# The end of a transformer layer pair: last blocks of the down projection finished bank by bank, post-norm in another order

## The chip, the cores and the metric

The kernel runs on one core of a Trainium2 chip. The metric is the device time of one execution, in microseconds. The core has TensorE (matmuls), VectorE, ScalarE and GpSimd for elementwise work and SyncE, which here issues DMAs. Each engine has its own instruction stream and runs it in order; they meet at semaphores.

## The reference, cut to what matters

Two layers run one after the other over 256 rows of width 2048, all in fp32. The second ends with a feed-forward block and its post-norm:

```python
def rmsnorm(x, g):
    y = xf * lax.rsqrt(jnp.mean(xf * xf, axis=-1, keepdims=True) + EPS)
    return (y * g.astype(jnp.float32)).astype(x.dtype)

ff = conv_ffn(h, w_up, conv_w, conv_b, w_down)   # (gelu(gate) * val) @ w_down, 5632 x 2048
r = r + rmsnorm(ff, ffn_post_g)                  # the last line; r[:, 16:] is the output
```

So each row of the output is r + ff * root * g, where the root belongs to the row (one over the square root of the mean square of that row of ff) and g to the column.

## The kernel before, in words

Every fp32 matmul is made of three: each operand is split in a high and a low part, and low*high, high*low and high*high are added up in PSUM (lines 1212 to 1214 for the down projection). Weights arrive by DMA in pieces of 128x1024 into four slots (SyncE, line 511). ScalarE writes the high part of a piece (line 1261), VectorE the low part (line 1766), which it announces with `lo_ready`; TensorE frees a slot with `used`.

The down projection runs over 11 panels `i` of 8 pieces `j`. A panel covers 512 of the 5632 inner channels: `kk = j // 2` is one of its four groups of 128 channels, `half = j % 2` one half of the 2048 output columns. The output is kept in all eight PSUM banks over the whole projection: bank n = 4*t + c holds the rows of block t (0 or 1, 128 rows each) and the columns 512*c to 512*c + 511. The four banks of block 0 are called `acc`, those of block 1 `psum_x` and `psum_y`. For a piece, TensorE does three matmuls for each of two banks of each block. In the last panel the pieces 4 to 7 are gone through twice: first for block 0, all four pieces, then for block 1. `down_done` is raised behind each of the two, so four banks are announced at once.

The epilogue (ScalarE lines 1739 to 1750, VectorE lines 2257 to 2276, GpSimd lines 765 to 768, SyncE lines 612 to 619) runs for t = 0 and then t = 1. ScalarE squares the four banks and collects the sum of each row (`ss8`, semaphore `fin_ss`). VectorE adds the four sums and scales them (lines 2262, 2263, `fin_v`). ScalarE makes the first guess of the root by Ln and Exp and squares it (lines 1748 to 1750, `fin_ls`). VectorE does one Newton step (lines 2266 to 2268). Then VectorE takes one bank after the other: PSUM times root times gain row `g_row` to `y_out` (recorded as line 1760, a helper, with `acc`, `psum_x` or `psum_y` as input). On even banks VectorE adds the residual `r_rows` itself (line 2276, `y_even`), on odd banks GpSimd does (line 767, `y_odd`). SyncE waits for the banks in order 0 to 7 and stores each with one DMA of 256 KB (line 617).

Of the kernel before, what the change touches and what calls it, by code (L numbers as in the profile page):

```python
# [24 lines left out]
ALU = mybir.AluOpType  # L25
ACT = mybir.ActivationFunctionType
AX = mybir.AxisListType

P = 128
D = 2048  # L30
DC = D // P
SEQ = 256
# [17 lines left out]
SLOTS = 4  # L50
# [134 lines left out]
def memory(nc, ctx, A):  # L185

    M = Memory()
    M.nc, M.A = nc, A
    base = 16512
    at = {"o": base}  # L190
# [142 lines left out]
    def sem(name):  # L333
        return ctx.enter_context(nc.semaphore(name))
# [83 lines left out]
    M.chain_a = sem("chain_a")  # L418
    M.chain_p = sem("chain_p")
    M.score_zero = sem("score_zero")  # L420
    M.y_even = sem("y_even")
    M.v2_ready = sem("v2_ready")
    M.y_odd = sem("y_odd")
    M.masks_done = sem("masks_done")
# [29 lines left out]
    down = A["w_ffn_down_2"].rearrange("(i k p) (h c) -> i k h p c", k=4, p=P, h=2)  # L454
# [49 lines left out]
def sp_program(M, sp):  # L504
# [29 lines left out]
    for g in range(4):  # L534
        for k in range(DC):
            n = DC * g + k
            s = n % ADA_SLOTS
# [56 lines left out]
    with sp.Fori(0, up.n // 2) as i:  # L594
        for part in range(2):
            for j in range(up.J):
                s = j % SLOTS
# [7 lines left out]
    down = job["down"]  # L605
    with sp.Fori(0, down.n) as i:
        for j in range(down.J):
            s = j % SLOTS
# [2 lines left out]

    out = A["out"].rearrange("a (t p) d -> p (a t) d", p=P)
    y = M.y[:, :].rearrange("p (t d) -> p t d", t=2)
    for n in range(8):
        t, c = n // 4, n % 4
        sp.wait_ge(M.y_even if n % 2 == 0 else M.y_odd, n // 2 + 1)
        sp.dma_start(out[:, t, c * PANEL:(c + 1) * PANEL], y[:, t, c * PANEL:(c + 1) * PANEL]
                     ).then_inc(M.stored, 16)
    sp.wait_ge(M.stored, 8 * 16)
# [2 lines left out]
def pool_program(M, pool):  # L622

    job = M.job
    ch = Chain(pool, M.chain_p)
# [10 lines left out]
    for t in range(2):  # L636
        part = M.dist[:, t * P:t * P + (t + 1) * P]
        n = (t + 1) * P
# [17 lines left out]
    for half in range(2):  # L656
        part = M.dup[:, half * IDX_DIM:(half + 1) * IDX_DIM]
# [39 lines left out]
    for t, (c0, n, rows) in enumerate(((0, 144, P), (144, ROWS, P), (416, ROWS, 2))):  # L697
        part = M.mask2[0:rows, c0:c0 + n]
# [26 lines left out]
    for g in range(4):  # L725
# [4 lines left out]
        else:  # L730
            first = 2 ** (g + 1) - 2
# [4 lines left out]
        part = dst[:, 2 * g:2 * g + 2, LIVE0:ROWS]  # L736
        if w > LIVE0 + 1:
# [4 lines left out]
        ins = pool.tensor_tensor(u[:, 2 * g:2 * g + 2, LIVE0:ROWS], part,  # L742
                                 u[:, 2 * g:2 * g + 2, LIVE0:ROWS], ALU.subtract)
# [5 lines left out]
    with pool.Fori(0, 4) as i:  # L749
        for m in range(4):  # L750
            pool.wait_ge(M.acc_free[m], job["pool_o"].free0[m] + i + 1)
            part = M.G[:, ds((4 * i + m) * LIVE, LIVE)]
# [9 lines left out]
        pool.tensor_tensor(M.F[:, ds(i * 4 * SEQ, 4 * SEQ)], M.gg[:, :], M.vt[:, :], ALU.mult  # L762
                           ).then_inc(M.F_ready, 1)

    for n in range(1, 8, 2):
        pool.wait_ge(M.y_part, n + 1)
        pool.tensor_tensor(M.y[:, n * 512:(n + 1) * 512], M.y[:, n * 512:(n + 1) * 512],
                           M.r_rows[:, n * 512:(n + 1) * 512], ALU.add).then_inc(M.y_odd, 1)


def pe_program(M, pe):
# [55 lines left out]
    for k in range(DC):  # L827
        out = M.acc[k % 4]
# [3 lines left out]
        for t in range(2):  # L832
            ins = transpose(out[:, META + t * P:META + (t + 1) * P], M.x_rows[:, t * D + k * P:t * D + (k + 1) * P])
# [286 lines left out]
    for j in range(4):  # L1120
        pe.wait_ge(M.lo_ready[j], w.raw0 + 1)
        pe.wait_ge(M.act_ready, M.mk["pool_w"] + 2 * (j + 1))
        for e in range(2):
            b_ = (2 * j + e) % 4
            pe.wait_ge(M.acc_free[b_], w.free0[b_] + j // 2)
            for k in range(2):
                a_hi, a_lo = w.rhs(2 * j + k)
                w_hi = M.hi[j][:, k * 256 + e * P:k * 256 + (e + 1) * P]
                w_lo = M.lo[j][:, k * 256 + e * P:k * 256 + (e + 1) * P]
                out = M.acc[b_][:, 0:LIVE]  # L1130
                pe.matmul(out, w_lo, a_hi, start=k == 0, stop=False)
                pe.matmul(out, w_hi, a_lo, start=False, stop=False)
                ins = pe.matmul(out, w_hi, a_hi, start=False, stop=k == 1)
# [55 lines left out]
    down = job["down"]  # L1189
    banks = [M.acc, M.val]  # L1190

    def down_panel(i, first=False, last=False):
        steps = [(j, (0, 1)) for j in range(down.J)]
        if last:
            steps = steps[:4] + [(j, (t,)) for t in range(2) for j in range(4, 8)]
        for j, rows in steps:
            s, kk, half = j % SLOTS, j // 2, j % 2
            pe.wait_ge(M.lo_ready[s], down.raw0 + down.turn(i, j) + 1)
            pe.wait_ge(M.dl_ready, 4 * i + kk + 1)
            for t in rows:  # L1200
                for e in range(2):
                    cb = 2 * half + e
                    out = banks[t][cb][:, 0:512]
                    start, stop = first and kk == 0, last and kk == 3
                    if start and t == 0:
                        pe.wait_ge(M.acc_free[cb], down.free0[cb])
                    if start and t == 1:
                        pe.wait_ge(M.val_free[cb], up.n // 2)
                    at = kk * SEQ + t * P
                    d_hi, d_lo = M.d_hi[:, at:at + P], M.d_lo[:, at:at + P]  # L1210
                    w_hi, w_lo = M.hi[s][:, e * 512:(e + 1) * 512], M.lo[s][:, e * 512:(e + 1) * 512]
                    pe.matmul(out, d_lo, w_hi, start=start, stop=False)  # L1212
                    pe.matmul(out, d_hi, w_lo, start=False, stop=False)  # L1213
                    ins = pe.matmul(out, d_hi, w_hi, start=False, stop=stop)  # L1214
            if last and j == down.J - 1:
                ins.then_inc(M.down_done, 1)
            elif rows != (0,):
                ins.then_inc(M.used[s], 1)

    down_panel(0, first=True)  # L1220
    with pe.Fori(0, down.n - 2) as i:
# [12 lines left out]
def act_program(M, act):  # L1234

    A, job = M.A, M.job
    ch = Chain(act, M.chain_a)
# [408 lines left out]
    up, down = job["up"], job["down"]  # L1646
# [90 lines left out]


    table(TABLE_LN_EXP)
    for t in range(2):  # L1740
        act.wait_ge(M.down_done, t + 1)
        for c in range(4):
            n = 4 * t + c
            ins = act.activation(M.F[:, n * 512:(n + 1) * 512], (M.acc, M.val)[t][c][:, 0:512], ACT.Square,
                                 accum_out=M.ss8[:, n:n + 1])
        ins.then_inc(M.fin_ss, 1)
        act.wait_ge(M.fin_v, t + 1)
        ch.step(act.activation(M.rsf[:, 2 + t:3 + t], M.rsf[:, t:t + 1], ACT.Ln))
        ch.step(act.activation(M.rsf[:, 2 + t:3 + t], M.rsf[:, 2 + t:3 + t], ACT.Exp, scale=-0.5))
        act.activation(M.rsf[:, 4 + t:5 + t], M.rsf[:, 2 + t:3 + t], ACT.Square).then_inc(M.fin_ls, 1)  # L1750


def dve_program(M, dve):

    job = M.job
    ch = Chain(dve, M.chain_v)
    store = M.store

    def stt(out, in0, scalar, in1, op0, op1):
        return dve.scalar_tensor_tensor(out, in0, scalar, in1, op0, op1)  # L1760
# [495 lines left out]

    dve.wait_ge(M.g_in, 16)
    dve.wait_ge(M.rr_done, 8)
    for t in range(2):
        v, y1, y2, tmp = (M.rsf[:, 2 * k + t:2 * k + t + 1] for k in range(4))  # L2260
        dve.wait_ge(M.fin_ss, t + 1)
        ch.step(dve.tensor_reduce(v, M.ss8[:, 4 * t:4 * t + 4], AX.X, ALU.add))
        dve.tensor_scalar(v, v, 1.0 / D, EPS, ALU.mult, ALU.add).then_inc(M.fin_v, 1)
        dve.wait_ge(M.fin_v, t + 1)
        dve.wait_ge(M.fin_ls, t + 1)
        ch.step(dve.tensor_tensor(tmp, v, y2, ALU.mult))
        ch.step(dve.tensor_scalar(tmp, tmp, -0.5, 1.5, ALU.mult, ALU.add))
        ch.step(dve.tensor_tensor(y1, y1, tmp, ALU.mult))
        for c in range(4):
            n = 4 * t + c  # L2270
            part = M.y[:, n * 512:(n + 1) * 512]
            stt(part, (M.acc, M.val)[t][c][:, 0:512], y1, M.g_row[:, c * 512:(c + 1) * 512], ALU.mult, ALU.mult
                ).then_inc(M.y_part, 1)
            if n % 2 == 0:
                dve.wait_ge(M.y_part, n + 1)
                dve.tensor_tensor(part, part, M.r_rows[:, n * 512:(n + 1) * 512], ALU.add).then_inc(M.y_even, 1)


def build(nc, A):
# [48 lines left out]
```

## Time and profile before

| What | us |
|---|---|
| median of 3 timed runs | 2081.86 |
| lowest, highest of them | 2078.61, 2082.34 |
| profiled execution, own time | 2076.07 |
| its span in the trace | 2074.2 |
| TensorE busy | 2028.6 |
| VectorE busy | 1286.7 |
| ScalarE busy | 989.6 |
| GpSimd busy | 139.1 |

The profile comes from one execution, recorded by the hardware. Times within it count from the start of its span; the own time of the execution holds 1.87 us more than the span. An engine's busy time is that of its instructions; matmuls overlap, so that each lasts longer than the distance to the next. The views used below are the page's table of engines, the timeline (every instruction with its start and duration), the view of one line, and the groups of instructions of one form.

### The profile page before, as it was taken

What the parts mean: (1) busy time and instruction counts of PE and PEld (TensorE: products, weight loads), DVE (VectorE), ACT (ScalarE), POOL (GpSimd) and SP (SyncE); (2) the same over time, 40 slices, a digit from 0 to 9 for tenths busy, and PEclk for the clock granted to TensorE, in tenths of its full rate; (3) what the DMA queues carried; (4) which work ended last, traced back from release to release, by engine and by line L of the source; (5) the groups of instructions that cost most, each with busy time, mean ns of one, the idle gap of its engine ahead of it and who ended that gap; (6) DMA issues with size and microseconds to landing.
All of it is one profiled execution on the core that took longest, in us unless ns stands there. A gap on an engine that the chain in (4) does not pass through costs nothing.

```text
span 2074.2 us, 39555 instructions
## 1 busy us (share of the span) xinstructions
PE 2028.6 (98%) x15344; PEld 1928.6 (93%) x15344; DVE 1286.7 (62%) x1642; ACT 989.6 (48%) x1430; POOL 139.1 (7%) x149
## 2 busy tenths in 40 slices
PE   6899999999999999999999999999999999999997
PEld 4899999999999999989889999999999999988885
DVE  6867885775666544444447663676776676665555
ACT  3135555555645544444444544654544445444443
POOL 0000000000002000000004111000010000000000
PEclk8689999999999999999999999999999999999999
DMA  9966665575555566555444655366556555655553
GB/s 358 383 225 230 246 202 160 167 274 158 151 184 174 168 177 173 163 147 145 139 136 152 200 186 182 103 192 187 179 172 194 190 172 182 211 197 190 191 192 122
DMA packets 188097, 391.66 MB, mean 189 GB/s; under 512 B 11955, under 2 KB 17632, under 8 KB 185568
## 3 DMA queue, kind: packets, MB, share of 16 engines
q1 hardware_dynamic: 186992, 388.03, 58.7%
q10 hardware_dynamic: 1024, 2.51, 0.4%
q8 instruction: 56, 0.92, 0.2%
q14 instruction: 25, 0.20, 0.0%
HBM read 388.39 MB, written 2.10 MB: 188 GB/s over the span
## 4 chain that ended last, share of the span: by engine, by line
PE 93%; DVE 3%; DMA 2%; issue 1%; ACT 1%; SPq 1%; POOLq 0%; POOL 0%; DVEq 0%; ACTq 0%
PE acc L801 21%; PE acc L802 20%; PE acc L803 20%; DMA ada_w<-in_w_ada 2%; PE psum_y L803 2%; PE psum_x L801 2%; PE psum_y L801 2%; PE psum_x L802 2%; PE psum_x L803 2%; PE psum_y L802 2%; PE acc L1213 2%; PE acc L1212 2%; PE acc L1214 2%; DVE ada_acc L1760 1%; PE psum_x L1213 1%; PE psum_y L1213 1%
## 5 line engine op out<-in xcount | busy, mean ns | idle before, releaser
L1766 DVE TENSOR_TENSOR w_lo<-raw,w_hi 128x1024 fp32r<-128x1024 f32 (+1 forms) x644 | 810.0, 1271 | 640.0 <-ACT w_hi L1261 637.1
L1261 ACT ACTIVATE w_hi<-raw 128x1024 fp32r<-128x1024 f32 (+1 forms) x644 | 672.0, 1050 | 806.7 <-PE acc L803 531.8
L801 PE MATMUL acc<-act_hi,w_lo 128*128 128x258 f32 (+2 forms) x3424 | 976.1, 285 | 3.0 <-ACT store L1367 1.4
L802 PE MATMUL acc<-act_lo,w_hi 128*128 128x258 f32 (+2 forms) x3424 | 965.3, 282 | 0.0
L803 PE MATMUL acc<-act_hi,w_hi 128*128 128x258 f32 (+2 forms) x3424 | 964.8, 282 | 0.0
L801 PEld LDWEIGHTS acc<-act_hi,w_lo 128*128 128x128 f32 x3424 | 648.4, 189 | 13.6 <-issue 11.8
L802 PEld LDWEIGHTS acc<-act_lo,w_hi 128*128 128x128 f32 x3424 | 647.6, 189 | 0.8 <-issue 0.5
L803 PEld LDWEIGHTS acc<-act_hi,w_hi 128*128 128x128 f32 x3424 | 647.4, 189 | 0.0
L801 PE MATMUL psum_x<-act_hi,w_lo 128*128 128x258 f32 x352 | 99.3, 282 | 0.0
L803 PE MATMUL psum_y<-act_hi,w_hi 128*128 128x258 f32 x352 | 99.1, 282 | 0.0
L802 PE MATMUL psum_x<-act_lo,w_hi 128*128 128x258 f32 x352 | 99.1, 282 | 0.0
L801 PE MATMUL psum_y<-act_hi,w_lo 128*128 128x258 f32 x352 | 99.1, 281 | 0.0
L802 PE MATMUL psum_y<-act_lo,w_hi 128*128 128x258 f32 x352 | 99.1, 281 | 0.0
L803 PE MATMUL psum_x<-act_hi,w_hi 128*128 128x258 f32 x352 | 99.0, 281 | 0.0
L762 POOL TENSOR_TENSOR ffn_act<-gelu_gate,conv_val 128x1024 f32 x11 | 35.2, 3204 | 516.2 <-DVE conv_val L1760 516.2
L1213 PE MATMUL acc<-w_lo,down_hi 128*128 128x512 f32 x176 | 69.4, 394 | 0.0
L1212 PE MATMUL acc<-w_hi,down_lo 128*128 128x512 f32 x176 | 69.0, 392 | 0.0
L1214 PE MATMUL acc<-w_hi,down_hi 128*128 128x512 f32 x176 | 68.3, 388 | 0.0
L1760 DVE SCALAR_TENSOR_TENSOR ada_acc<-ada_w,silu_c,ada_acc 128x1024 f32<-128x1024 f32 x48 | 61.6, 1284 | 10.7 <-DMA ada_w<-in_w_ada 7.9
L802 PEld LDWEIGHTS psum_x<-act_lo,w_hi 128*128 128x128 f32 x352 | 66.3, 188 | 0.0
L801 PEld LDWEIGHTS psum_x<-act_hi,w_lo 128*128 128x128 f32 x352 | 66.3, 188 | 0.0
L803 PEld LDWEIGHTS psum_y<-act_hi,w_hi 128*128 128x128 f32 x352 | 66.3, 188 | 0.0
(302 smaller groups left out, 2292.2 us busy)
## 6 DMA issues: line engine op xcount, KB each, us to landing
raw<-in_w_in SPq DMA_DIRECT2D x272, 512.0 KB, 3.7
raw<-in_w_ffn_up SPq DMA_DIRECT2D x176, 512.0 KB, 4.5
raw<-in_w_ffn_down SPq DMA_DIRECT2D x88, 512.0 KB, 3.5
ada_w<-in_w_ada SPq DMA_DIRECT2D x64, 512.0 KB, 9.5
raw<-in_w_out SPq DMA_DIRECT2D x64, 512.0 KB, 4.1
ada_x<-in_w_ada SPq DMA_DIRECT2D x16, 1024.0 KB, 5.8
raw<-in_w_attn_o SPq DMA_DIRECT2D x16, 512.0 KB, 3.6
raw<-in_w_pool_o SPq DMA_DIRECT2D x16, 512.0 KB, 4.7
```

The lines of the kernel that those rows point to most:

```text
L762: pool.tensor_tensor(M.F[:, ds(i * 4 * SEQ, 4 * SEQ)], M.gg[:, :], M.vt[:, :], ALU.mult).then_inc(M.F_ready, 1)
L801: pe.matmul(out, w_lo, a_hi, start=c == 0, stop=False)
L802: pe.matmul(out, w_hi, a_lo, start=False, stop=False)
L803: ins = pe.matmul(out, w_hi, a_hi, start=False, stop=last)
L1212: pe.matmul(out, d_lo, w_hi, start=start, stop=False)
L1213: pe.matmul(out, d_hi, w_lo, start=False, stop=False)
L1214: ins = pe.matmul(out, d_hi, w_hi, start=False, stop=stop)
L1261: act.activation(M.hi[s][:, 0:job.width], M.raw[s][:, 0:job.width], ACT.Copy).then_inc(M.hi_ready[s], 1)
L1760: return dve.scalar_tensor_tensor(out, in0, scalar, in1, op0, op1)
L1766: dve.tensor_tensor(M.lo[s][:, 0:job.width], M.raw[s][:, 0:job.width], M.hi[s][:, 0:job.width].bitcast(FP32), ALU.subtract).then_inc(M.lo_ ...
```

## The change

In the last panel the pieces 0 to 3 stay as they are. The pieces 4 to 7 are no longer gone through piece by piece, but bank by bank: for block 0 and then block 1, for each of the four banks, the six matmuls of kk = 2 and kk = 3. `down_done` is raised once per bank.

ScalarE squares a bank as soon as it is announced and raises `fin_ss` for each. VectorE multiplies a bank by the gain row right after its squares are taken, without the root (`times_gain`, `y_part`). When the root is there (`fin_rs`), one operation per bank is left: on banks 0, 2, 4, 6 and 7 VectorE multiplies `y_out` by the root and adds the residual in one instruction (`added`, `y_added`); on banks 1, 3 and 5 ScalarE multiplies by the root (`times_root`, `y_scaled`) and GpSimd adds the residual (`y_odd`). SyncE stores in the order 0, 1, 2, 3, 4, 6, 5, 7. The order on ScalarE and VectorE is written out by hand.

```diff
@@ -611,9 +613,13 @@
 
     out = A["out"].rearrange("a (t p) d -> p (a t) d", p=P)
     y = M.y[:, :].rearrange("p (t d) -> p t d", t=2)
-    for n in range(8):
+    vector, pool = (0, 2, 4, 6, 7), (1, 3, 5)
+    for n in (0, 1, 2, 3, 4, 6, 5, 7):
         t, c = n // 4, n % 4
-        sp.wait_ge(M.y_even if n % 2 == 0 else M.y_odd, n // 2 + 1)
+        if n in vector:
+            sp.wait_ge(M.y_added, vector.index(n) + 1)
+        else:
+            sp.wait_ge(M.y_odd, pool.index(n) + 1)
         sp.dma_start(out[:, t, c * PANEL:(c + 1) * PANEL], y[:, t, c * PANEL:(c + 1) * PANEL]
                      ).then_inc(M.stored, 16)
     sp.wait_ge(M.stored, 8 * 16)
@@ -762,8 +768,8 @@
         pool.tensor_tensor(M.F[:, ds(i * 4 * SEQ, 4 * SEQ)], M.gg[:, :], M.vt[:, :], ALU.mult
                            ).then_inc(M.F_ready, 1)
 
-    for n in range(1, 8, 2):
-        pool.wait_ge(M.y_part, n + 1)
+    for i, n in enumerate((1, 3, 5)):
+        pool.wait_ge(M.y_scaled, i + 1)
         pool.tensor_tensor(M.y[:, n * 512:(n + 1) * 512], M.y[:, n * 512:(n + 1) * 512],
                            M.r_rows[:, n * 512:(n + 1) * 512], ALU.add).then_inc(M.y_odd, 1)
 
@@ -1191,9 +1197,7 @@
 
     def down_panel(i, first=False, last=False):
         steps = [(j, (0, 1)) for j in range(down.J)]
-        if last:
-            steps = steps[:4] + [(j, (t,)) for t in range(2) for j in range(4, 8)]
-        for j, rows in steps:
+        for j, rows in steps[:4] if last else steps:
             s, kk, half = j % SLOTS, j // 2, j % 2
             pe.wait_ge(M.lo_ready[s], down.raw0 + down.turn(i, j) + 1)
             pe.wait_ge(M.dl_ready, 4 * i + kk + 1)
@@ -1201,7 +1205,7 @@
                 for e in range(2):
                     cb = 2 * half + e
                     out = banks[t][cb][:, 0:512]
-                    start, stop = first and kk == 0, last and kk == 3
+                    start = first and kk == 0
                     if start and t == 0:
                         pe.wait_ge(M.acc_free[cb], down.free0[cb])
                     if start and t == 1:
@@ -1211,11 +1215,26 @@
                     w_hi, w_lo = M.hi[s][:, e * 512:(e + 1) * 512], M.lo[s][:, e * 512:(e + 1) * 512]
                     pe.matmul(out, d_lo, w_hi, start=start, stop=False)
                     pe.matmul(out, d_hi, w_lo, start=False, stop=False)
-                    ins = pe.matmul(out, d_hi, w_hi, start=False, stop=stop)
-            if last and j == down.J - 1:
+                    ins = pe.matmul(out, d_hi, w_hi, start=False, stop=False)
+            ins.then_inc(M.used[s], 1)
+        if not last:
+            return
+        for t in range(2):
+            for cb in range(4):
+                half, e = cb // 2, cb % 2
+                out = banks[t][cb][:, 0:512]
+                for kk in (2, 3):
+                    j = 2 * kk + half
+                    s = j % SLOTS
+                    pe.wait_ge(M.lo_ready[s], down.raw0 + down.turn(i, j) + 1)
+                    pe.wait_ge(M.dl_ready, 4 * i + kk + 1)
+                    at = kk * SEQ + t * P
+                    d_hi, d_lo = M.d_hi[:, at:at + P], M.d_lo[:, at:at + P]
+                    w_hi, w_lo = M.hi[s][:, e * 512:(e + 1) * 512], M.lo[s][:, e * 512:(e + 1) * 512]
+                    pe.matmul(out, d_lo, w_hi, start=False, stop=False)
+                    pe.matmul(out, d_hi, w_lo, start=False, stop=False)
+                    ins = pe.matmul(out, d_hi, w_hi, start=False, stop=kk == 3)
                 ins.then_inc(M.down_done, 1)
-            elif rows != (0,):
-                ins.then_inc(M.used[s], 1)
 
     down_panel(0, first=True)
     with pe.Fori(0, down.n - 2) as i:
@@ -1737,17 +1756,38 @@
 
 
     table(TABLE_LN_EXP)
-    for t in range(2):
-        act.wait_ge(M.down_done, t + 1)
-        for c in range(4):
-            n = 4 * t + c
-            ins = act.activation(M.F[:, n * 512:(n + 1) * 512], (M.acc, M.val)[t][c][:, 0:512], ACT.Square,
-                                 accum_out=M.ss8[:, n:n + 1])
+
+    def square_sums(n):
+        t, c = n // 4, n % 4
+        act.wait_ge(M.down_done, n + 1)
+        ins = act.activation(M.F[:, n * 512:(n + 1) * 512], (M.acc, M.val)[t][c][:, 0:512], ACT.Square,
+                             accum_out=M.ss8[:, n:n + 1])
         ins.then_inc(M.fin_ss, 1)
+
+    def root(t):
         act.wait_ge(M.fin_v, t + 1)
         ch.step(act.activation(M.rsf[:, 2 + t:3 + t], M.rsf[:, t:t + 1], ACT.Ln))
         ch.step(act.activation(M.rsf[:, 2 + t:3 + t], M.rsf[:, 2 + t:3 + t], ACT.Exp, scale=-0.5))
         act.activation(M.rsf[:, 4 + t:5 + t], M.rsf[:, 2 + t:3 + t], ACT.Square).then_inc(M.fin_ls, 1)
+
+    def times_root(n):
+        t = n // 4
+        act.wait_ge(M.y_part, n + 1)
+        act.wait_ge(M.fin_rs, t + 1)
+        act.activation(M.y[:, n * 512:(n + 1) * 512], M.y[:, n * 512:(n + 1) * 512], ACT.Copy,
+                       scale=M.rsf[:, 2 + t:3 + t]).then_inc(M.y_scaled, 1)
+
+    for n in range(4):
+        square_sums(n)
+    root(0)
+    square_sums(4)
+    times_root(1)
+    square_sums(5)
+    times_root(3)
+    square_sums(6)
+    square_sums(7)
+    root(1)
+    times_root(5)
 
 
 def dve_program(M, dve):
@@ -2256,24 +2296,50 @@
 
     dve.wait_ge(M.g_in, 16)
     dve.wait_ge(M.rr_done, 8)
-    for t in range(2):
-        v, y1, y2, tmp = (M.rsf[:, 2 * k + t:2 * k + t + 1] for k in range(4))
-        dve.wait_ge(M.fin_ss, t + 1)
+
+    def times_gain(n):
+        t, c = n // 4, n % 4
+        dve.wait_ge(M.fin_ss, n + 1)
+        dve.tensor_tensor(M.y[:, n * 512:(n + 1) * 512], (M.acc, M.val)[t][c][:, 0:512],
+                          M.g_row[:, c * 512:(c + 1) * 512], ALU.mult).then_inc(M.y_part, 1)
+
+    def mean_square(t):
+        v = M.rsf[:, t:t + 1]
+        dve.wait_ge(M.fin_ss, 4 * t + 4)
         ch.step(dve.tensor_reduce(v, M.ss8[:, 4 * t:4 * t + 4], AX.X, ALU.add))
         dve.tensor_scalar(v, v, 1.0 / D, EPS, ALU.mult, ALU.add).then_inc(M.fin_v, 1)
+
+    def root(t):
+        v, y1, y2, tmp = (M.rsf[:, 2 * k + t:2 * k + t + 1] for k in range(4))
         dve.wait_ge(M.fin_v, t + 1)
         dve.wait_ge(M.fin_ls, t + 1)
         ch.step(dve.tensor_tensor(tmp, v, y2, ALU.mult))
         ch.step(dve.tensor_scalar(tmp, tmp, -0.5, 1.5, ALU.mult, ALU.add))
-        ch.step(dve.tensor_tensor(y1, y1, tmp, ALU.mult))
-        for c in range(4):
-            n = 4 * t + c
-            part = M.y[:, n * 512:(n + 1) * 512]
-            stt(part, (M.acc, M.val)[t][c][:, 0:512], y1, M.g_row[:, c * 512:(c + 1) * 512], ALU.mult, ALU.mult
-                ).then_inc(M.y_part, 1)
-            if n % 2 == 0:
-                dve.wait_ge(M.y_part, n + 1)
-                dve.tensor_tensor(part, part, M.r_rows[:, n * 512:(n + 1) * 512], ALU.add).then_inc(M.y_even, 1)
+        dve.tensor_tensor(y1, y1, tmp, ALU.mult).then_inc(M.fin_rs, 1)
+
+    def added(n):
+        t = n // 4
+        part = M.y[:, n * 512:(n + 1) * 512]
+        dve.wait_ge(M.fin_rs, t + 1)
+        dve.wait_ge(M.y_part, n + 1)
+        stt(part, part, M.rsf[:, 2 + t:3 + t], M.r_rows[:, n * 512:(n + 1) * 512], ALU.mult, ALU.add
+            ).then_inc(M.y_added, 1)
+
+    for n in range(3):
+        times_gain(n)
+    mean_square(0)
+    times_gain(3)
+    root(0)
+    times_gain(4)
+    added(0)
+    times_gain(5)
+    added(2)
+    times_gain(6)
+    mean_square(1)
+    times_gain(7)
+    root(1)
+    for n in (4, 6, 7):
+        added(n)
 
 
 def build(nc, A):
```

## Rows read from the trace of the kernel before

**Rows 1.** The page, busy us (share of the span) and instructions of each engine.

```profile
PE 2028.6 (98%) x15344; PEld 1928.6 (93%) x15344; DVE 1286.7 (62%) x1642; ACT 989.6 (48%) x1430; POOL 139.1 (7%) x149
```

**Rows 2.** Timeline of TensorE: start us, duration us, engine, line, operation, tiles.

```profile
2049.30 0.39 PE L1212 MATMUL acc<-w_hi,down_lo 128*128 128x512 f32 x1
...
2060.06 0.39 PE L1214 MATMUL psum_y<-w_hi,down_hi 128*128 128x512 f32 x1
```

**Rows 3.** Timeline of ScalarE from the last splits on (brackets: idle time before, releaser).

```profile
2050.57 1.28 ACT L1241 ACT_TABLE_LOAD   x1
2054.99 0.60 ACT L1744 ACTIVATE ffn_act<-acc 128x512 f32<-128x512 f32 x1 [3.13 <-PE acc L1214]
...
2057.19 0.22 ACT L1744 ACTIVATION_READ_ACCUMULATOR ffn_act<-acc 128x1 f32 x1
2057.93 0.20 ACT L1748 ACTIVATE final_stats<-final_stats 128x1 f32<-128x1 f32 x1 [0.52 <-DVE final_stats L2263]
...
2058.40 0.20 ACT L1750 ACTIVATE final_stats<-final_stats 128x1 f32<-128x1 f32 x1
2060.48 0.60 ACT L1744 ACTIVATE ffn_act<-psum_x 128x512 f32<-128x512 f32 x1 [1.88 <-PE psum_y L1214]
2060.97 0.19 ACT L1744 ACTIVATION_READ_ACCUMULATOR ffn_act<-psum_x 128x1 f32 x1
```

**Rows 4.** Timeline of VectorE, the last splits and the epilogue.

```profile
2047.90 1.23 DVE L1766 TENSOR_TENSOR w_lo<-raw,w_hi 128x1024 fp32r<-128x1024 f32 x1 [1.19 <-ACT w_hi L1261]
2050.59 1.23 DVE L1766 TENSOR_TENSOR w_lo<-raw,w_hi 128x1024 fp32r<-128x1024 f32 x1 [1.46 <-ACT w_hi L1261]
2057.55 0.16 DVE L2262 TENSOR_REDUCE final_stats<-sumsq_parts 128x1 f32<-128x4 f32 x1 [5.74 <-ACT ffn_act L1744]
...
2059.28 0.75 DVE L1760 SCALAR_TENSOR_TENSOR y_out<-acc,final_stats,post_gain_rows 128x512 f32<-128x512 f32 x1
2060.07 0.69 DVE L2276 TENSOR_TENSOR y_out<-y_out,r_rows 128x512 f32<-128x512 f32 x1
...
2062.12 1.20 DVE L2276 TENSOR_TENSOR y_out<-y_out,r_rows 128x512 f32<-128x512 f32 x1
2063.24 0.74 DVE L1760 SCALAR_TENSOR_TENSOR y_out<-acc,final_stats,post_gain_rows 128x512 f32<-128x512 f32 x1
2063.90 0.14 DVE L2262 TENSOR_REDUCE final_stats<-sumsq_parts 128x1 f32<-128x4 f32 x1
...
2065.04 0.30 DVE L2266 TENSOR_TENSOR final_stats<-final_stats 128x1 f32<-128x1 f32 x1 [0.81 <-ACT final_stats L1750]
...
2065.75 0.75 DVE L1760 SCALAR_TENSOR_TENSOR y_out<-psum_x,final_stats,post_gain_rows 128x512 f32<-128x512 f32 x1
```

**Rows 5.** Timeline of GpSimd in the epilogue, the first two of its four adds.

```profile
2061.50 1.27 POOL L767 TENSOR_TENSOR y_out<-y_out,r_rows 128x512 f32<-128x512 f32 x1 [233.82 <-DVE y_out L1760]
2064.06 1.26 POOL L767 TENSOR_TENSOR y_out<-y_out,r_rows 128x512 f32<-128x512 f32 x1 [1.29 <-DVE y_out L1760]
```

**Rows 6.** The last store's issue, and the line view of the eight stores.

```profile
2071.81 0.33 SPq L617 DMA_DIRECT2D out<-y_out  x1
...
DMA to landing us min/median/max: 2.0/2.1/2.2
```

**Rows 7.** Timeline of the up projection: one product by GpSimd, one VectorE split.

```profile
1505.10 3.20 POOL L762 TENSOR_TENSOR ffn_act<-gelu_gate,conv_val 128x1024 f32 x1 [42.51 <-DVE conv_val L1760]
1505.96 3.42 DVE L1766 TENSOR_TENSOR w_lo<-raw,w_hi 128x1024 fp32r<-128x1024 f32 x1
```

**Rows 8.** ScalarE's groups by form: busy us, mean ns, idle before.

```profile
L1729 ACT ACTIVATE down_hi<-ffn_act 128x256 fp32r x40 | 16.0, 400 | 0.0
L1261 ACT ACTIVATE w_hi<-raw 128x512 fp32r<-128x512 f32 x12 | 7.4, 626 | 16.1 <-PE acc L803 16.1
L1664 ACT ACTIVATE act_hi<-rT,cols 128x258 fp32r<-128x258 f32 x16 | 7.3, 502 | 8.5 <-DVE rT L2191 8.5
```

More of the change, by code:

```diff
@@ L420, in memory @@
     M.score_zero = sem("score_zero")
-    M.y_even = sem("y_even")
+    M.y_added = sem("y_added")
+    M.y_scaled = sem("y_scaled")
+    M.fin_rs = sem("fin_rs")
     M.v2_ready = sem("v2_ready")
```

## The prediction, made before the result was known

> **What bounds the kernel now.** First the share of busy time: TensorE is busy 98% of the span [rows 1], so up to its last matmul nothing but matmuls counts. Then the end of the timeline, engine by engine. Matmuls start every 0.229 us; the 48 of the two row blocks that are finished apart run from 2049.30 to 2060.06 + 0.39 = 2060.45 [rows 2]. Behind that stand 13.8 us of epilogue up to 2074.2. The change touches only the order of those 48 matmuls and this epilogue, so its worth is read from there.
>
> The path through the epilogue before: the last block lands at 2060.45, ScalarE squares four banks at a pitch of 0.57 (from 2054.99 to the last read at 2057.19 in the first block; from 2060.48, so to 2062.9, in the second), but VectorE is still busy with the first block: its last multiply starts at 2063.24, so the second reduction starts at 2063.90, 1.0 us after its input was there [rows 3, 4]. From the reduction to a usable root the first block needed 2057.55 to 2059.28, 1.73 us (0.03 of it hand-over) [rows 4]; the second has it at 2065.75. Then VectorE passes over four banks (four multiplies of 0.75 from PSUM, two adds), and two adds of 1.26 are GpSimd's [rows 4, 5]. The last store is issued at 2071.81, 6.06 us after the root, and lands 2.1 us later; 0.3 more closes the span [rows 6].
>
> **Two engines, one lock.** VectorE's add of a bank takes 0.69 alone, but 1.20 at 2062.12, where GpSimd runs from 2061.50 to 2062.77: the add ends 0.55 after GpSimd does. A 128x1 multiply at 2065.04 takes 0.30 instead of 0.16 and ends with GpSimd's operation, at 2065.33 [rows 4, 5]. The multiply at 2063.24 reads PSUM and one SBUF tile and, like the other multiplies from PSUM, keeps its 0.75. So an operation with two SBUF inputs waits for GpSimd to finish. It goes the other way too: at 1505.10 GpSimd takes 3.20 for 1024 elements, where twice its 1.26 for 512 is 2.5, with a VectorE split ahead of it; and the next split takes 3.42 instead of 1.23 and ends 1.08 after GpSimd [rows 5, 7]. I read there: whoever holds goes first, and then the one that is waiting.
>
> **The change, part by part.**
>
> (1) Matmuls bank by bank. Same 48 matmuls, none added. The first bank now needs the piece in slot 2 after 3 matmuls (2049.30 + 0.69 = 2049.99, before after 12) and the piece in slot 3 after 15 (2052.73, before after 18). They are split by 2047.90 + 1.23 = 2049.13 and 2050.59 + 1.23 = 2051.82 [rows 4]: cover of 0.86 and 0.91 us, cost 0. Without the cover each microsecond that a piece is later goes into TensorE's end and into the time. The sixteen extra waits of TensorE's queue are on semaphores long set. No DMA is moved in front of another; SyncE has issued the weights well before. Gain: banks are ready every 6 x 0.229 = 1.37 us, at 2050.83, 2052.20, 2053.57, 2054.95, 2056.33, 2057.70, 2059.07 and 2060.45 instead of four at 2054.95 and four at 2060.45.
>
> (2) Squares and root of block 0. The table load ends at 2051.85, squares 0 to 3 start at 2051.9, 2052.5, 2053.6, 2054.99; the fourth has read its sum 0.68 later, at 2055.67 (2054.99 to 2055.67 as at 2060.48 plus 0.49 plus 0.19) [rows 3]. VectorE reacts after 0.14 (2057.19 + 0.22 to 2057.55) [rows 3, 4]. Its gain multiplies 0 to 2 (now tensor by tensor from PSUM, 0.74 as the nearest row) lie beside. Reduction at 2055.82, ScalarE's Ln, Exp, Square 2056.2 to 2056.87, root usable at 2057.52, 1.76 before. Gain multiply 3 lies in the wait for ScalarE.
>
> (3) Block 1 is what decides; it cannot end before 2060.45. ScalarE squares bank 4 from 2056.89 to 2057.57, then scales bank 1. A copy of 512 elements costs 0.63, of 256 0.40, and the form with a 128x1 multiplier 0.50 for 258 [rows 8], so 0.63 + 0.10 = 0.73 (bounds 0.63 and 0.80): 2057.55 to 2058.28. Square 5 ends at 2058.9, scale 3 at 2059.5, square 6 at 2060.1, square 7 starts at 2060.49 and ends at 2061.17. ScalarE is thus in time.
> VectorE: gain multiply 4 from 2057.71 to 2058.45 and then the fused add of bank 0. This is scalar times tensor plus tensor, both in SBUF; no such operation of 512 elements stands in the trace. Bounds 0.69 (the add) and 0.75 (the fused form from PSUM) [rows 4]; I take 0.75 at a pitch of 0.67, and that it waits for GpSimd as the adds do. It wants to start at 2058.38; GpSimd's add of bank 1 wants to start at 2058.28 + 0.05 = 2058.33. A hair's breadth, and whoever is first holds the other up.
> I take GpSimd first. Bank 1 is added 2058.33 to 2059.59, fused add 0 ends 2060.15, GpSimd's bank 3 has waited for it and runs 2060.15 to 2061.41. Gain multiply 5 (no lock) to 2060.8, fused add 2 wants 2060.73 and ends 2061.96, gain multiply 6 to 2062.6, the reduction at 2062.55. Its input was there at 2061.31, so VectorE is again 1.2 late. Plus 1.70: root of block 1 at 2064.25. That is 1.5 earlier than 2065.75.
>
> (4) After the root. Fused adds 4, 6 and 7 start at +0.03. Scale 5 on ScalarE takes 0.04 + 0.73, GpSimd wants to start at +0.82; fused add 6 started at +0.70 and holds until +1.41; GpSimd runs to +2.67; fused add 7 waits and ends 0.55 later, at +3.22. Store 7 is issued at +3.25 = 2067.5. Before it was +6.06: 2.8 gained. Stores 5 and 7 follow each other by 0.55; issues take 0.33 and land in 2.1, so one doesn't push the other.
>
> Sum: 2071.81 - 2067.5 = 4.3 us. Span 2074.2 - 4.3 = 2069.9, own time of the profiled execution 2076.07 - 4.3 = 2071.8. The three timed runs have a median of 2081.86, 5.8 above the profiled execution, and lie 3.7 apart; the epilogue holds nothing that would be stretched with them, so I take the same 4.3 off: 2077.6.
>
> **A rule beside the rows.** The rows show the wait only for tensor-tensor operations; whether the fused form with two SBUF inputs waits too is not seen. The Trainium skill, SBUF — State Buffer, section "Who interferes with whom", says that any VectorE instruction with two SBUF inputs contends with a GpSimd instruction that reads SBUF, that the one that started first has the port for its whole length and that the other fully blocks; this speaks against the change, which makes all five of VectorE's last operations such ones, with GpSimd's beside them. By the rule the sum is the 4.3 above; if only the forms of the rows waited, it would be the 6.6 of rival B.
>
> **Rivals.**
> A. VectorE is first at 2058.4. Fused add 0 ends 2059.1, GpSimd's bank 1 2060.4, fused add 2 2060.9, gain multiply 6 2061.6, reduction 2061.5, root 2063.2, last store 2066.45: gain 5.4, time 2076.5. For it: the margin of 0.05 us. Against it: GpSimd comes first in my sum.
> B. The fused adds don't wait. The reduction starts when its input is there, 2061.33, root 2063.03, GpSimd's bank 5 ends last at +2.08, store 7 behind it at +2.2: 2065.2, gain 6.6, time 2075.3. Against it: no operation with two SBUF inputs in rows 4 passes beside GpSimd.
> C. GpSimd holds on to the lock between banks 1 and 3. Fused add 0 then ends at 2061.4, gain 5 2062.1, add 2 2062.7, reduction 2063.3, root 2065.0, last store 2068.25: gain 3.6, time 2078.3. Against it: the split that got its turn before GpSimd did [rows 7]. The same size has a case where hand-overs to GpSimd or scale 5 are 0.5 to 1 us dearer than I put them.
> D. The chain eats its gain: block 1's root comes no earlier and the last stores queue up; gain 0 to 2, time 2080 to 2082. For it: VectorE was late for its reduction already and gets more in-order work ahead of it; against it: that work is taken from behind the root.
> E. Slower: bank by bank makes TensorE wait for slots 2 and 3. The cover is 0.86 us. The kernel is slower as a whole from the point at which a piece comes 0.86 + 4.3 = 5.2 us later than in this trace. Pieces are split 2.7 us apart; one that comes two pieces late (5.4) gives 2082.1, four pieces late (10.8) 2087.5. Against it: both pieces wait for slots that the unchanged first half of the panel frees, and the weights are there.
>
> **How the numbers follow.** My forecast 0.40, A 0.25, B 0.10, C 0.14, D 0.07, E 0.04. What this kernel's measurement can tell from no change is about 0.2%, 4.2 us: the forecast lies on that bound. The spread of the runs moves a median by some 1.5 us; the forecast then comes out faster in about half of the cases, A in four of five, B nearly always, C in one of four, D never: 0.20 + 0.20 + 0.09 + 0.04 = 0.53. Slower 0.04, the rest 0.43 the same. The range: from B and A with a low median (2073.5) to C and the upper part of D (2080.6).
>
> **What would show it.** TensorE's last matmul still at about 2060.4 and no gap in the last 48 (part 1, E). First square right behind the table load, first root at 2057.5 (part 2). Fused adds of 1.2 to 1.8 us wherever GpSimd runs, and a GpSimd add of 1.8 behind one (part 3; 0.75 and 1.26 everywhere would be B; the order at 2058.4 tells A from mine; a fused add of over 2.4 is C). The second reduction at 2062.5, the root at 2064.2, the last store 3.3 behind it (part 4). Wrong I am if TensorE ends late, if the second root is not over 1 us earlier, or if the last store comes over 4 us after it.

## The result, and the profile after

| What | before | changed |
|---|---|---|
| median, us | 2078.64 (11 runs) | 2071.17 (11 runs) |
| lowest, highest | 2076.58, 2083.93 | 2070.39, 2081.80 |
| profiled execution, own time | 2076.07 | 2070.87 |
| its span | 2074.2 | 2069.0 |

The ratio is 0.9965, 95% interval 0.9952 to 0.9978: faster by 0.35%, 4.6 to 10 us of the kernel before. The kernel before had 2081.86 as the median of the three runs that the prediction started from; eight more brought it to 2078.64. The forecast was 2077.6, in a range from 2073.5 to 2080.6. The direction is right; the size is not, and the time lies below the range.

The epilogue of the changed kernel, ScalarE's timeline first (start us, duration us, engine, line, operation, tiles; in brackets the idle time before it and who ended it). It answers to [rows 3].

```profile
2051.00 1.28 ACT L1260 ACT_TABLE_LOAD   x1
2052.29 0.60 ACT L1763 ACTIVATE ffn_act<-acc 128x512 f32<-128x512 f32 x1
...
2055.91 0.19 ACT L1763 ACTIVATION_READ_ACCUMULATOR ffn_act<-acc 128x1 f32 x1
...
2056.99 0.20 ACT L1771 ACTIVATE final_stats<-final_stats 128x1 f32<-128x1 f32 x1
2057.09 0.58 ACT L1763 ACTIVATE ffn_act<-psum_x 128x512 f32<-128x512 f32 x1
2057.57 0.19 ACT L1763 ACTIVATION_READ_ACCUMULATOR ffn_act<-psum_x 128x1 f32 x1
2057.93 0.72 ACT L1777 ACTIVATE y_out<-y_out,final_stats 128x512 f32<-128x512 f32 x1 [0.17 <-DVE final_stats L2318]
...
2060.91 0.60 ACT L1763 ACTIVATE ffn_act<-psum_y 128x512 f32<-128x512 f32 x1 [0.49 <-PE psum_y L1236]
2061.40 0.19 ACT L1763 ACTIVATION_READ_ACCUMULATOR ffn_act<-psum_y 128x1 f32 x1
```

VectorE's timeline, to be held against [rows 4]:

```profile
2057.80 0.69 DVE L2303 TENSOR_TENSOR y_out<-psum_x,post_gain_rows 128x512 f32<-128x512 f32 x1
2058.40 0.74 DVE L1800 SCALAR_TENSOR_TENSOR y_out<-y_out,final_stats,r_rows 128x512 f32<-128x512 f32 x1
2059.26 0.69 DVE L2303 TENSOR_TENSOR y_out<-psum_x,post_gain_rows 128x512 f32<-128x512 f32 x1
2059.87 0.98 DVE L1800 SCALAR_TENSOR_TENSOR y_out<-y_out,final_stats,r_rows 128x512 f32<-128x512 f32 x1
...
2061.63 0.16 DVE L2309 TENSOR_REDUCE final_stats<-sumsq_parts 128x1 f32<-128x4 f32 x1 [0.17 <-ACT ffn_act L1763]
...
2063.36 1.41 DVE L1800 SCALAR_TENSOR_TENSOR y_out<-y_out,final_stats,r_rows 128x512 f32<-128x512 f32 x2
...
2064.70 1.75 DVE L1800 SCALAR_TENSOR_TENSOR y_out<-y_out,final_stats,r_rows 128x512 f32<-128x512 f32 x1
```

GpSimd's three adds, to be held against [rows 5]:

```profile
2058.73 1.57 POOL L773 TENSOR_TENSOR y_out<-y_out,r_rows 128x512 f32<-128x512 f32 x1 [230.62 <-ACT y_out L1777]
2060.26 1.72 POOL L773 TENSOR_TENSOR y_out<-y_out,r_rows 128x512 f32<-128x512 f32 x1
...
2064.22 1.67 POOL L773 TENSOR_TENSOR y_out<-y_out,r_rows 128x512 f32<-128x512 f32 x1 [2.25 <-ACT y_out L1777]
```

And SyncE's last two stores, to be held against [rows 6]:

```profile
2065.92 0.33 SPq L623 DMA_DIRECT2D out<-y_out  x1
...
2066.47 0.33 SPq L623 DMA_DIRECT2D out<-y_out  x1
```

What to see. TensorE's last matmul starts at 2060.49 and so ends at 2060.88, 0.43 later than before; from there to the end of the span it is now 8.12 us where it was 13.75, a gain of 5.63. The second reduction, at 2061.63, follows its input (2061.40 + 0.19) at once; before it came 1.0 late. Root to last store is 3.11 (2063.36 to 2066.47) instead of 6.06. From the last store's issue to the end of the span it is 2.53 instead of 2.39. Each of GpSimd's adds takes 1.57 to 1.72 instead of 1.26 because it waits for a fused add of VectorE first, and a fused add beside GpSimd takes 0.98 or 1.75 instead of 0.74.

In what follows the **tail** is the time from the end of TensorE's last matmul to the end of the span. The spans are given to 0.1 us, so a tail is good to 0.05. It is the measure to use, because the part ahead of it is not the same twice. The unchanged code of the changed kernel, in two executions, has GpSimd's first copy of the second layer's attention at:

```profile
L716 POOL COPY head_row<-ident x8: 281/283/284, 813.7 to 1052.1; 8x128 f32 x7, 8x128 f32<-8x128 f32 x1
```

```profile
L716 POOL COPY head_row<-ident x8: 279/284/285, 820.5 to 1058.9; 8x128 f32 x7, 8x128 f32<-8x128 f32 x1
```

(View of a tile: durations in ns, then first and last start in us.) The first belongs to an execution with a span of 2067.5, the second to one of 2074.3: all of the 6.8 us between them has come about before 814 us, and both have a tail of 8.15 to 8.17. The two executions were taken on different chips, but the eleven timed runs of the second, all on one chip, lie 7.8 us apart too (2070.35 to 2078.14). No kernel here touches that part.

### The profile page after: what moved, and what is told of

Same layout as the page of the kernel before. It is cut to its first block, busy times and chain, and to the rows that moved or that the text cites. A ratio compares the mean times of both kernels' runs of the same rounds, so it can differ in the third digit from the quotient of the medians.

```text
span 2069.0 us, 39574 instructions
## 1 busy us (share of the span) xinstructions
PE 2025.1 (98%) x15344; PEld 1925.7 (93%) x15344; DVE 1287.3 (62%) x1643; ACT 991.5 (48%) x1433; POOL 139.0 (7%) x148
## 4 chain that ended last, share of the span: by engine, by line
PE 93%; DVE 3%; DMA 2%; issue 1%; ACT 1%; SPq 1%; DVEq 0%; ACTq 0%
PE acc L807 21%; PE acc L808 20%; PE acc L809 20%; DMA ada_w<-in_w_ada 2%; PE psum_y L808 2%; PE psum_x L808 2%; PE psum_y L809 2%; PE psum_x L809 2%; PE psum_x L807 2%; PE psum_y L807 2%; PE acc L1217 2%; PE acc L1216 2%; PE acc L1218 2%; DVE ada_acc L1800 1%; PE psum_y L1217 1%; PE psum_x L1217 1%
## 5 line engine op out<-in xcount | busy, mean ns | idle before, releaser
L807 PEld LDWEIGHTS psum_y<-act_hi,w_lo 128*128 128x128 f32 x352 | 66.3, 188 | 0.0
L808 PEld LDWEIGHTS psum_y<-act_lo,w_hi 128*128 128x128 f32 x352 | 66.3, 188 | 0.0
L809 PEld LDWEIGHTS psum_x<-act_hi,w_hi 128*128 128x128 f32 x352 | 66.3, 188 | 0.0
```

The lines of the kernel that those rows point to most:

```text
L807: pe.matmul(out, w_lo, a_hi, start=c == 0, stop=False)
L809: ins = pe.matmul(out, w_hi, a_hi, start=False, stop=last)
```

## The experiments

**The changed kernel again**, twice, beside the variants.

> The changed kernel unaltered, beside the variants. From the end of the last matmul to the end of the span 8.1 us (13.75 before). Theory 1, the whole gain is the epilogue's: about 5.6 us, ratio near 0.9973. Theory 2, something ahead of the epilogue got faster too: ratio near 0.9965 again and TensorE's last matmul earlier than in the kernel before.

> The changed kernel a third time. If the gain is the epilogue's alone: ratio near 0.9973, last matmul to end 8.1 us as in both traces before. If TensorE also ends earlier: near 0.9965.

Measured: ratios 0.9969 (0.9957 to 0.9981) and 0.9973 (0.9959 to 0.9987), tails 8.15 and 8.17. With the first result that is three ratios of 0.9965, 0.9969 and 0.9973, 5.6 to 7.3 us, and the tail's 5.6 lies within each interval. TensorE's last matmul ended at 2059.35 and at 2066.13, once earlier and once later than the 2060.45 of the kernel before. Nothing ahead of the epilogue needs to have got faster; the first ratio's surplus over 5.6 us cannot be told from the spread of the runs.

**One part alone: banks early, old arithmetic.**

```diff
-        act.wait_ge(M.down_done, t + 1)
         for c in range(4):
             n = 4 * t + c
+            act.wait_ge(M.down_done, n + 1)
```

(with the changed kernel's order of matmuls, and the rest of the kernel before)

> Only the first part: matmuls bank by bank and squares bank by bank; root, multiply and add as before. If taking the arithmetic out from behind the root is what pays, little is left: VectorE's pass over block 0 starts 1.7 us earlier, but its adds wait for GpSimd, the second reduction is some 0.7 us late, and 6.06 us still follow the root: last matmul to end 11.7 us, gain 2.0 us, ratio 0.9990. Rival, the earlier banks are what pays: 9.5 us or less, gain over 4.

Measured: ratio 0.9990 (0.9981 to 0.9999), tail 12.06, so 1.7 us gained. Its VectorE timeline shows what the head start is worth:

```profile
2058.54 0.75 DVE L1773 SCALAR_TENSOR_TENSOR y_out<-acc,final_stats,post_gain_rows 128x512 f32<-128x512 f32 x1
...
2061.37 1.21 DVE L2289 TENSOR_TENSOR y_out<-y_out,r_rows 128x512 f32<-128x512 f32 x1
2062.50 0.74 DVE L1773 SCALAR_TENSOR_TENSOR y_out<-acc,final_stats,post_gain_rows 128x512 f32<-128x512 f32 x1
2063.16 0.14 DVE L2275 TENSOR_REDUCE final_stats<-sumsq_parts 128x1 f32<-128x4 f32 x1
```

TensorE ended at 2061.44, so the pass over block 0 starts 2.90 ahead of that and not 1.17: 1.7 earlier, and all of the gain. The rest has only moved with it. The last square has been read by 2062.16, the reduction again starts 1.0 later, behind block 0's four banks (0.7 was expected), and the root is still followed by 6.06 us (2065.01 to the last store at 2071.06). Early banks alone give 1.7 of the 5.6.

**The other part alone: new arithmetic, matmuls piece by piece.**

```diff
-                ins = pe.matmul(out, d_hi, w_hi, start=False, stop=kk == 3)
-                ins.then_inc(M.down_done, 1)
+                    ins = pe.matmul(out, d_hi, w_hi, start=False, stop=stop)
+                    if stop:
+                        ins.then_inc(M.down_done, 1)
```

(in the loop over pieces of the kernel before, which goes through pieces 4 to 7 once for each block)

> Only the second part: the new epilogue, but the last four pieces in the old order (banks of a block are ready as pairs at its end, announced one by one). Theory: ScalarE's fourth square of block 1 comes behind the scale operations that now stand in its queue after later squares, about 1.2 us late; last matmul to end 9.3 us, gain 4.4 us. Rival, without early banks the new epilogue is worth nothing: over 12 us.

Measured: ratio 0.9984 (0.9975 to 0.9993), tail 9.61, 4.1 us gained. On ScalarE the two scales now stand ahead of squares whose banks have come:

```profile
2063.17 0.60 ACT L1750 ACTIVATE ffn_act<-psum_x 128x512 f32<-128x512 f32 x1 [1.66 <-PE psum_x L1220]
...
2063.76 0.71 ACT L1764 ACTIVATE y_out<-y_out,final_stats 128x512 f32<-128x512 f32 x1
...
2066.12 0.60 ACT L1750 ACTIVATE ffn_act<-psum_y 128x512 f32<-128x512 f32 x1
```

And on VectorE the second fused add and the reduction:

```profile
2065.76 1.16 DVE L1787 SCALAR_TENSOR_TENSOR y_out<-y_out,final_stats,r_rows 128x512 f32<-128x512 f32 x1
2066.84 0.68 DVE L2290 TENSOR_TENSOR y_out<-psum_y,post_gain_rows 128x512 f32<-128x512 f32 x1
2067.45 0.14 DVE L2296 TENSOR_REDUCE final_stats<-sumsq_parts 128x1 f32<-128x4 f32 x1
```

TensorE ended at 2065.19 and the last square starts 0.93 later (about 1.2 was expected); in the changed kernel it is 0.03. That is 0.9 of the 1.5 us that are missing against the changed kernel. The other 0.6 is VectorE's: its fused add waits for GpSimd, and the reduction starts 1.33 behind the last square's start instead of 0.72. So 4.1 of the 5.6 come from the arithmetic, and 1.5 from the order of the matmuls on top of it (1.7 by itself): the two hardly overlap.

**The order that the prediction assumed, forced.**

```diff
     times_gain(4)
+    dve.wait_ge(M.y_scaled, 1)
+    for k in range(3):
+        dve.tensor_scalar(M.cq[:, k:k + 1], M.c1[:, 0:1], 1.0, 0.0, ALU.mult, ALU.add)
     added(0)
```

> The order of the prediction is forced at bank 0: VectorE waits until ScalarE has scaled bank 1 and does three 128x1 operations more, so GpSimd's add of bank 1 starts first. Theory (turns at the lock, as in the prediction's forecast): fused add 0 ends 0.55 us behind GpSimd, GpSimd's bank 3 waits for it, fused add 2 waits in turn, the second reduction comes 1.1 us later than in the changed kernel, last matmul to end 9.2 us. Rival (slack ahead of the second reduction takes it up): 8.1 to 8.4 us.

Measured: tail 9.30. VectorE, and GpSimd's first two adds:

```profile
2059.11 1.70 DVE L1800 SCALAR_TENSOR_TENSOR y_out<-y_out,final_stats,r_rows 128x512 f32<-128x512 f32 x1
2060.74 0.68 DVE L2303 TENSOR_TENSOR y_out<-psum_x,post_gain_rows 128x512 f32<-128x512 f32 x1
2061.34 1.16 DVE L1800 SCALAR_TENSOR_TENSOR y_out<-y_out,final_stats,r_rows 128x512 f32<-128x512 f32 x1
...
2063.02 0.14 DVE L2309 TENSOR_REDUCE final_stats<-sumsq_parts 128x1 f32<-128x4 f32 x1
```

```profile
2058.97 1.30 POOL L773 TENSOR_TENSOR y_out<-y_out,r_rows 128x512 f32<-128x512 f32 x1 [230.63 <-ACT y_out L1777]
2060.22 1.73 POOL L773 TENSOR_TENSOR y_out<-y_out,r_rows 128x512 f32<-128x512 f32 x1
```

GpSimd's bank 1 goes first (to 2060.27), the fused add ends 0.54 after it (2060.81), GpSimd's bank 3 has waited for that (to 2061.95), and the second fused add ends 0.55 after it (2062.50). The reduction comes 1.88 behind the last square's start instead of 0.72. It is the forecast's sequence, turn by turn, and costs 1.2 us. GpSimd starts 2.13 ahead of TensorE's end (2061.10), where the forecast had it. VectorE's wait on purpose adds nothing of its own: it is over at 2059.11, and GpSimd is busy up to 2060.27. The margin on which the order hangs is known from the changed kernel: VectorE was there 0.33 before GpSimd (2058.40 and 2058.73). Had GpSimd won that race by coming 0.33 earlier, its add would have ended earlier too; 1.2 is the price of this order with GpSimd where it is.

**No second SBUF input on VectorE.**

```diff
-        dve.tensor_tensor(M.y[:, n * 512:(n + 1) * 512], (M.acc, M.val)[t][c][:, 0:512],
+        dve.tensor_tensor(bank, bank,
                           M.g_row[:, c * 512:(c + 1) * 512], ALU.mult).then_inc(M.y_part, 1)
...
-        stt(part, part, M.rsf[:, 2 + t:3 + t], M.r_rows[...], ALU.mult, ALU.add
+        stt(part, (M.acc, M.val)[t][n % 4][:, 0:512], M.rsf[:, 2 + t:3 + t], M.r_rows[...], ALU.mult, ALU.add
```

(`bank` is the PSUM bank; ScalarE's scale reads it too)

> The gain multiply writes back into its PSUM bank, and fused add and scale read PSUM: they keep one SBUF input, so the lock with GpSimd should not hold them. Theory (two SBUF inputs are what waits): no fused add over 0.8 us, GpSimd's adds 1.1 to 1.2 each, last store 2.1 us behind the second root instead of 3.1, last matmul to end 7.1 us, some 1 us less than the changed kernel. Rival (any VectorE operation waits beside GpSimd, or PSUM in place is dearer): 8.1 us or more. A third way: four stores within 1.5 us queue behind each other, then 7.5.

Measured: ratio 0.9972 (0.9962 to 0.9983), tail 7.76. VectorE and GpSimd behind the second root:

```profile
2063.32 0.75 DVE L1800 SCALAR_TENSOR_TENSOR y_out<-psum_x,final_stats,r_rows 128x512 f32<-128x512 f32 x1
2063.99 1.40 DVE L1800 SCALAR_TENSOR_TENSOR y_out<-psum_y,final_stats,r_rows 128x512 f32<-128x512 f32 x2
```

```profile
2064.15 1.27 POOL L773 TENSOR_TENSOR y_out<-y_out,r_rows 128x512 f32<-128x512 f32 x1 [2.95 <-ACT y_out L1777]
```

No fused add takes more than 0.75, GpSimd's takes 1.27 beside two of them, and all is computed 2.1 us behind the root. But the tail is only 0.36 shorter, where 1 us was expected. The view of the DMA engines over the last 7 us (window from 2062 us, 40 slices of 0.175 us, their busy share in tenths in each) says why; first this variant, then the changed kernel:

```profile
DMA  9999930000000000299999999999999950000000
```

```profile
DMA  9993299970000000099999997007999999910000
```

The changed kernel's last four stores leave a gap between the second and the third; this one's fill some 16 slices without one. Four stores are 1.05 MB, and at 386 GB/s, which the same view gives for many of the full slices, they take 2.7 us. Computing the last banks earlier than that no longer helps.

**GpSimd writes, but reads nothing.**

```diff
-        pool.tensor_tensor(M.y[...], M.y[...], M.r_rows[...], ALU.add).then_inc(M.y_odd, 1)
+        pool.memset(M.F[:, 4096 + 1280 * i:4096 + 1280 * (i + 1)], 0.0).then_inc(M.y_odd, 1)
```

> GpSimd writes 1280 zeros per partition elsewhere (about as long as its add) and reads nothing; banks 1, 3 and 5 go out without the residual. Theory (what VectorE waits for is GpSimd's reading of SBUF): fused adds of 0.75 throughout, last one 2.1 us behind the second root, last matmul to end 7.7 us, as the four last stores then queue. Rival (any GpSimd operation on SBUF holds the port): fused adds of 0.98 and 1.75 as before, 8.1 us.

Measured: tail 7.75. VectorE's three fused adds behind the root, with GpSimd's operation beside them:

```profile
2068.13 2.08 DVE L1799 SCALAR_TENSOR_TENSOR y_out<-y_out,final_stats,r_rows 128x512 f32<-128x512 f32 x3
```

```profile
2068.97 1.16 POOL L773 MEMSET ffn_act<- 128x1280 f32 x1 [3.13 <-ACT y_out L1776]
```

Three in 2.08 where the changed kernel takes 3.09 (2063.36 to 2066.45). VectorE has the same two SBUF inputs, and GpSimd is busy about as long (1.16, against 1.26 for an add that waits for nothing); only its reading is gone. That and the variant before take away one side of the conflict each, and either is enough. The Trainium skill, SBUF — State Buffer, section "Who interferes with whom", says just this: a VectorE instruction with two SBUF inputs contends with a GpSimd instruction that reads SBUF and not with one that only writes it; the numbers above agree.

**The last store from a second queue.** The PSUM variant, with store 7 issued by ScalarE (`act.wait_ge(M.y_added, 5)`, `act.dma_start(...)`) and not by SyncE behind store 5.

> Gains in PSUM as before, but the last store is issued by ScalarE, not by SyncE behind store 5, so it is issued 0.35 us earlier. Theory (four stores of 256 KB at 0.69 us each run without a gap from the first store's start, the DMA engines are the bound): last matmul to end 7.7 us, no change. Rival (the issue on one queue is what is late): 7.4 us.

Measured: tail 7.79, no change. ScalarE issued it at:

```profile
2063.99 0.40 ACTq L1793 DMA_DIRECT2D out<-y_out  x1
```

That is 2.1 behind the root (2061.89) where SyncE's came at about 2.5, and nothing was won: this tail ends with the DMA engines.

**Bank 5 on VectorE too.**

```diff
-    vector, pool = (0, 2, 4, 6, 7), (1, 3, 5)
+    vector, pool = (0, 2, 4, 5, 6, 7), (1, 3)
...
-    for n in (4, 6, 7):
+    for n in (4, 5, 6, 7):
         added(n)
```

(ScalarE's scale and GpSimd's add of bank 5 are gone with it, and the stores go in the order 0 to 7)

> Bank 5 is finished by VectorE with a fourth fused add instead of by ScalarE and GpSimd. Theory (with two SBUF inputs VectorE and GpSimd take turns, so GpSimd's add lengthens the tail by its full 1.13 us where a fused add costs 0.67): last fused add ends 2.8 us behind the second root instead of 3.1, last matmul to end 7.8 us against 8.1. Rival (GpSimd's share is a real relief): 8.5 us or more.

> The variant with bank 5 on VectorE, now timed. By its trace 6.0 us less than the kernel before and 0.4 us less than the changed kernel: ratio near 0.9971; the 0.4 us (0.02%) cannot be told from the changed kernel by timing.

Measured: tails 7.71 and 7.74, ratio 0.9972 (0.9958 to 0.9986). The four fused adds behind the second root, in one row:

```profile
2060.87 2.74 DVE L1799 SCALAR_TENSOR_TENSOR y_out<-y_out,final_stats,r_rows 128x512 f32<-128x512 f32 x4
```

Four fused adds by one engine take 2.74; three with GpSimd beside take 3.09. Handing the last bank to GpSimd costs more than it saves here. The tail is 0.4 less than the changed kernel's; in the timed runs that 0.02% cannot be seen. It is the tail of the three variants before it (7.75 to 7.79), within what a tail is good to, although those have computed all by 2.1 behind the root and this one by 2.74. The view of its DMA engines (window 2059 to 2066.1) shows why:

```profile
DMA  9999991299950000000299999999999999920000
```

Its last four stores run without a gap too. Four variants that finish their arithmetic at different times thus end alike, and the time that the four stores take in a row is what they share.

## Why the prediction missed

**Bottleneck and cover.** TensorE up to its last matmul, then the epilogue: right. Part 1 cost nothing: the splits of slots 2 and 3 ended 0.85 and 0.91 us before they were needed, where the sum had 0.86 and 0.91, and the 48 matmuls keep their 0.229 (2049.72 to 2060.49 in 47 steps). Rival E, and D, are out.

**Part 2.** The first square stands right behind the table load, and the first root is usable 3.04 before TensorE's end (2.93 by the sum). Right.

**Part 3 failed, at the race for the lock.** The prediction named it a hair's breadth and took GpSimd first. GpSimd came when it was said to, 2.12 before TensorE's end by the sum and 2.15 in the trace, though by luck: the root was 0.11 earlier, and the hand-overs to ScalarE and to GpSimd took 0.09 and 0.08 and not 0.03 and 0.05, which nearly makes up for it. VectorE came 0.41 earlier than put down (2.48 before TensorE's end against 2.07), which its own and ScalarE's rows explain. Square 4 starts 0.10 after the start of the 128x1 Square ahead of it (2056.99 to 2057.09), where the sum spent 0.22. And VectorE's reaction to the read sum is 0.04 (2057.76 to 2057.80), where the sum took the 0.14 of [rows 3, 4], a case in which VectorE had been idle for 5.7 us. The fused add starts 0.60 after the multiply, not 0.67. That makes 0.12, 0.10 and 0.07, and square 4 stood another 0.1 earlier with the root ahead of it. So it is rival A's order, and better than A's sum by 0.3: with VectorE that much earlier, GpSimd's bank 1 ends 0.58 ahead of TensorE's end and not 0.05, the second fused add 0.03 ahead of it and not 0.45 behind, the reduction met its input, and the root is used 2.48 behind TensorE's end, against 3.80 in the forecast and 2.75 in A. This one term is 1.3 us. The forced order put the root at 3.64, near the forecast's 3.80: the mechanism was right and the order was not.

**Part 4.** Root to last store +3.14 counted as the forecast counts it (3.11 from the fused add's start), forecast +3.25; the third fused add waits for GpSimd's bank 5, which waits for the second, as worked out. Right. What the sum left out is the way from the last store's issue to the end, which it took for unchanged and which is 0.14 longer; the two nearly cancel.

**The rule.** Taking the fused add for one that waits was right; rival B's 0.75 everywhere came only in the variants that removed one side of the conflict. But it did not have to be left open. The trace of the kernel before has fused operations with two SBUF inputs beside GpSimd (view of the tile `act_lo`, then VectorE's and GpSimd's timelines at 1193 us):

```profile
L1760 DVE SCALAR_TENSOR_TENSOR act_lo<-gates,act_hi x16: 416/419/971, 1186.9 to 1212.9; 128x258 fp32r<-128x258 f32 x16
1193.47 0.72 DVE L1760 SCALAR_TENSOR_TENSOR act_lo<-gates,act_hi 128x258 fp32r<-128x258 f32 x1
1194.11 0.97 DVE L1760 SCALAR_TENSOR_TENSOR act_lo<-gates,act_hi 128x258 fp32r<-128x258 f32 x1
1193.86 0.94 POOL L753 TENSOR_TENSOR gates<-gates  x1
```

Of sixteen, the two that meet GpSimd take 0.72 and 0.97 instead of 0.42, and GpSimd's add runs between them (it ends at 1194.80, the second at 1195.08). The prediction took one thing more from its page than stands there for this case: the Trainium skill, SBUF — State Buffer, section "Who interferes with whom", states that the first one holds the ports for the whole instruction where it speaks of VectorE's two-port modes. That it goes for two SBUF inputs as well is shown by these rows, and they would have told the forecast from rival B before any run. The prediction's other reading, that multiplies from PSUM do not wait, holds, but not by its example: at 2063.24 GpSimd is idle (2062.77 to 2064.06). It is shown four microseconds on:

```profile
2067.81 0.74 DVE L1760 SCALAR_TENSOR_TENSOR y_out<-psum_y,final_stats,post_gain_rows 128x512 f32<-128x512 f32 x1
2067.97 1.26 POOL L767 TENSOR_TENSOR y_out<-y_out,r_rows 128x512 f32<-128x512 f32 x1 [2.65 <-DVE y_out L1760]
```

**The sum and the range.** The tail gained 5.63; the forecast said 4.3, A said 5.4. The time itself was further off, 2071.17 against 2077.6, by 6.4 us, and the lock explains 1.3 of them. 3.2 come from the base: the median of three runs stood that much above that of eleven. The rest, 1.9, is the first comparison against the tail (7.5 by the medians, 5.6 by the trace); by their ratios the repeats give 6.4 and 5.6, so it is spread of the runs. The profiled execution's own time, 2070.87, was forecast as 2071.8. The range reckoned with 1.5 us of the runs' spread, too little for a base of three runs 3.7 apart. That the time fell outside the range is thus the base's doing: with the 3.2 on top it would be 2074.4, inside it. That the gain was put too small is the order at the lock.

## What to carry to other kernels

Work that needs only part of an answer (here the gain, which doesn't need the root) belongs ahead of it: it gave 4.1 of 5.6 us. Finishing results one by one, at no more matmuls, gave 1.5 to 1.7, with such work there to take them or without. Before an elementwise pass is split over VectorE and GpSimd, count their SBUF inputs: with two on VectorE's side and a GpSimd operation that reads SBUF they take turns, and the pass is nearly as long as the sum. Where the order of two engines hangs on less than the hand-overs are known to (here 0.05 us, with an error of 0.41), both orders belong in the sum. And for an effect of some microseconds measure from a fixed event in the trace to the end, not by the median of three runs.

## What the runs showed of the hardware that was not expected

The turns are strict in these traces. Where both engines had an operation waiting, the one that waited went next each time, never the one that had just run: GpSimd's three adds in the changed kernel end 1.16, 1.13 and 1.12 after the fused add ahead of them, and the fused adds behind the first and the last 0.55 and 0.56 after GpSimd. That is less than the two take alone, 1.26 and 0.74; by these numbers an estimated 0.1 to 0.2 us of an operation's own time passes while it waits.

A hand-over cost less on an engine that had just worked. In the changed kernel VectorE reacted to ScalarE's read after 0.03 to 0.04 us five times, idle for at most 0.68 us before, and after 0.14 at the first, idle for 0.88 (2052.98 to 2053.12). The kernel before has the 0.14 behind 5.74 us idle, the two variants with one part alone 0.15 behind 4.00 and 0.13 behind 1.94. Why, no run here shows.
